# Modulation rows of an encoder block: broadcast from DRAM in place of diagonals and products with ones

## The edit

Pairs 1 and 2 of the conditioning product are no longer turned into columns. VectorE adds their part of `b_ada` (loaded ahead, equal on 32 partitions each) to the product's rows where they lie, for the expert scale also `(1 + scale) * g_ffn`, and one row of each group of 32 is written to a small DRAM tensor `rows_dram`. Three DMAs with a partition stride of zero read the gate, scale and shift rows back onto 128 partitions, and two more read the experts' gate onto 64. The diagonals on GpSimd and VectorE, their products with ones and the copies on ScalarE go. ScalarE waits for the writes before its first exponential, since the attention overwrites the rows' buffer. The semaphores' declarations are left out below.

```diff
@@ -64,6 +64,7 @@
     acc_dram = nc.dram_tensor("acc_dram", (2 * S + 2 * SLOTS, HALF), F32).ap()
     h2_dram = nc.dram_tensor("h2_dram", (4 * S, QUART), F32).ap()
     bias_dram = nc.dram_tensor("bias_dram", (HEADS, REL + 1), F32).ap()
+    rows_dram = nc.dram_tensor("rows_dram", (2, 4, HALF), F32).ap()
     skew_dram = nc.dram_tensor("skew_dram", (P, HEADS, REL + 1), F32).ap()
     ctx = ExitStack()
...
@@ -137,6 +137,8 @@
         biasrow = WORK[0:HEADS, 3328:3328 + REL + 1]
         sgw = WORK[:, 4352:4608].rearrange("p (k r) -> p k r", r=32)
         modrow = WORK[:, 4608:5120]
+        addrow = [WORK[:, 5120:5632], WORK[:, 5632:6144]]
+        growrow = WORK[0:64, 5120:5632]
         b1raw = WORK[0:96, 2048:4096]
         b1s = WORK[0:96, 5120:6144].bitcast(BF16)
         b2raw = WORK[0:96, 1024:2048]
...
@@ -365,6 +364,11 @@
             load_ada(0)
             for i, c in enumerate((slice(512, 1536), slice(1536, 2048), slice(0, 512))):
                 sp.dma_start(w_in[:, :, c], win_v[:, :, c]).then_inc(in_win[i], 16)
+            small = A["small_rows"].tensor
+            for pair in range(2):
+                for j in range(4):
+                    sp.dma_start(addrow[pair][32 * j:32 * j + 32, :],
+                                 bass.AP(small, 2 * D + 2 * (pair + 1) * D + 512 * j, [[0, 32], [1, 512]])).then_inc(in_add, 16)
             sp.wait_ge(ada_mm, 1)
             load_ada(1)
             sp.wait_ge(bias_out, 16)
@@ -372,6 +376,11 @@
                 .then_inc(skew_out, 16)
             sp.wait_ge(ada_mm, 2)
             load_ada(2)
+            sp.wait_ge(modrow_ok, 2)
+            sp.dma_start(rows_dram[0, :, :], modrow[0:P:32, :]).then_inc(rows_out, 16)
+            for j in range(2):
+                sp.dma_start(growrow[32 * j:32 * j + 32, :], bass.AP(small, D + 512 * j, [[0, 32], [1, 512]]))\
+                    .then_inc(in_grow, 16)
             sp.wait_ge(proj_mm, 16)
             sp.dma_start(wf.rearrange("p (g d) -> p g d", g=GROUPS), A["w_fourier"].rearrange("l g c d -> c (l g) d"))\
                 .then_inc(in_wf, 16)
@@ -391,12 +400,16 @@
             def load_w2(e, b, n):
                 sp.dma_start(w2b[b][:, 2 * n:2 * n + 2, :], w2_v[:, e, 2 * n:2 * n + 2, :]).then_inc(in_w[b][4 + n], 16)
-            sp.wait_ge(ada_mm, 3)
+            sp.wait_ge(modrow_ok, 3)
+            sp.dma_start(rows_dram[1, :, :], modrow[0:P:32, :]).then_inc(rows_out, 16)
             for n in range(4):
                 load_w1(0, 0, n)
             sp.wait_ge(fy_mm, GROUPS)
             sp.dma_start(w_out[:, 0:KD - 1, :], wout_v[:, 0:KD - 1, :]).then_inc(in_wout[0], 16)
-            sp.wait_ge(row_mm, 3)
+            sp.wait_ge(rows_out, 32)
+            rows = rows_dram.tensor
+            for tile, at in ((gate_row, 0), (scale_row, 2 * D), (shift_row, D)):
+                sp.dma_start(tile, bass.AP(rows, at, [[0, P], [1, D]])).then_inc(in_rows, 16)
             sp.dma_start(wr, wr_v).then_inc(in_wr, 16)
             sp.wait_ge(prob_tr, 16)
             sp.dma_start(w_out[:, KD - 1:KD, :], wout_v[:, KD - 1:KD, :]).then_inc(in_wout[1], 16)
@@ -420,6 +433,10 @@
                 sp.dma_start(h2_v[:, t, :], xn2[:, t, :]).then_inc(h2_out, 16)
             sp.wait_ge(x1_out, 16 * NT)
             load_w1(1, 1, 0)
+            sp.wait_ge(b1_ok, 1)
+            for c in range(2):
+                sp.dma_start(grow[32 * c:32 * c + 32, :], bass.AP(rows, 3 * D + 512 * c, [[0, 32], [1, 512]]))\
+                    .then_inc(in_ggate, 16)
             sp.wait_ge(h2_out, 16 * NT)
             sp.wait_ge(h2_tr, NT)
             load_w1(1, 1, 1)
@@ -468,6 +485,8 @@
             def ada(pair):
+                if pair:
+                    pe.wait_ge(modrow_ok, pair)
                 for k in range(KD):
                     if k % 2 == 0:
                         pe.wait_ge(in_ada[k // 2], 16 * (pair + 1))
@@ -476,15 +495,15 @@
                                          wada[:, k, j * 512:(j + 1) * 512],
                                          start=(k == 0), stop=(k == KD - 1))
                 last.then_inc(ada_mm, 1)
-                pe.wait_ge(modrow_ok, pair + 1)
-                for c in range(4):
-                    last = pe.transpose(bank[7][:, c * P:(c + 1) * P], modrow[:, c * P:(c + 1) * P], ident)
-                last.then_inc(mod_tr, 1)
             pe.wait_ge(sg_ok, 1)
             pe.wait_ge(biasrow_ok, 1)
             pe.wait_ge(prm_ok, 1)
             ada(0)
+            pe.wait_ge(modrow_ok, 1)
+            for c in range(4):
+                last = pe.transpose(bank[7][:, c * P:(c + 1) * P], modrow[:, c * P:(c + 1) * P], ident)
+            last.then_inc(mod_tr, 1)
             pe.wait_ge(xn_ok, NT)
             for j in range(KD):
@@ -549,16 +568,7 @@
                 last.then_inc(fy_mm, 1)
-            def modulation_row(r):
-                pe.wait_ge(diag_ok, r + 1)
-                if r >= 1:
-                    pe.wait_ge(row_ok, r)
-                for c in range(2):
-                    last = pe.matmul(bank[6 + c][:, :], ones, diag[:, c * 512:(c + 1) * 512], start=True, stop=True)
-                last.then_inc(row_mm, 1)
-            pe.wait_ge(mod_ok, 3)
+            pe.wait_ge(modrow_ok, 3)
             pe.wait_ge(fy_ok, GROUPS)
             pe.wait_ge(qk_ok, 8)
             for n in range(16 + 6):
@@ -571,8 +581,6 @@
                         last = pe.matmul(bank[2 * (n % 2) + m][:, :], qk[r, h, qt * P:(qt + 1) * P], qk[r, 4 + h, :],
                                          start=True, stop=True)
                     last.then_inc(score_mm, 1)
-                if 1 <= n <= 3:
-                    modulation_row(n - 1)
                 if n >= 8 and n % 4 == 0:
                     pe.wait_ge(o_sq, n // 4 - 1)
                     pe.matmul(bank[7][:, :], ones, qk[:, n // 4 - 2, :], start=True, stop=True).then_inc(oss_mm, 1)
@@ -592,8 +600,6 @@
                     pe.wait_ge(aT_ok, n - 2)
                     if hh:
                         pe.wait_ge(mixo_ok, hh)
-                    else:
-                        pe.wait_ge(row_ok, 3)
                     for k in range(NT):
                         last = pe.matmul(bank[6][:, :], v[:, k, hh * DV:(hh + 1) * DV],
                                          aT[:, hh % 2, k, :], start=(k == 0), stop=(k == NT - 1))
@@ -736,11 +742,6 @@
                     last.then_inc(down_mm[n], 1)
             pe.wait_ge(table_ok, 1)
-            pe.wait_ge(diag2_ok, 1)
-            for c in range(2):
-                last = pe.matmul(bank[6][32 * c:32 * c + 32, :], ones[:, 0:32], diag2[:, c * 512:(c + 1) * 512],
-                                 start=True, stop=True)
-            last.then_inc(grow_mm, 1)
             slot_gates(range(NT * TOPK)).then_inc(blkg_mm, 1)
             turn_rows(0)
             up(0, 0, 1, False)
@@ -841,6 +842,7 @@
             for g in range(GROUPS):
                 act.wait_ge(fy_mm, g + 1)
                 act.activation(mixT[:, g, :], bank[4 + g % 2][:, :], ACT.Copy).then_inc(fy_ok, 1)
+            act.wait_ge(rows_out, 32)
             for n in range(16 + 6):
                 if n < 16:
                     act.wait_ge(logits_ok, n + 1)
@@ -848,12 +850,6 @@
                         last = act.activation(ebuf[n % 3][:, m, :], ebuf[n % 3][:, m, :], ACT.Exp,
                                               bias=amax[:, n, m:m + 1], accum_out=asum[:, n, m:m + 1])
                     last.then_inc(exp_ok, 1)
-                if 1 <= n <= 3:
-                    row = (gate_row, scale_row, shift_row)[n - 1]
-                    act.wait_ge(row_mm, n)
-                    for c in range(2):
-                        last = act.activation(row[:, c * 512:(c + 1) * 512], bank[6 + c][:, :], ACT.Copy)
-                    last.then_inc(row_ok, 1)
                 if n >= 7 and n % 4 == 3:
                     h = (n - 7) // 4
                     act.wait_ge(pv_mm, h + 1)
@@ -894,8 +890,6 @@
             def copy_y():
                 act.activation(ytmp, bank[4][2 * SLOTS:4 * SLOTS, :], ACT.Copy).then_inc(ytmp_ok, 1)
-            act.wait_ge(grow_mm, 1)
-            act.activation(grow, bank[6][0:2 * SLOTS, :], ACT.Copy).then_inc(grow_ok, 1)
             act.wait_ge(blkg_mm, 1)
             act.activation(gslot[:, :], bank[4][0:2 * SLOTS, 0:UNITS], ACT.Copy).then_inc(gslot_ok, 1)
             act.wait_ge(x_tr, 1)
@@ -967,24 +961,30 @@
             for t in range(NT):
                 dve.tensor_scalar(xn[:, t, :], x[:, t, :], rstd[:, t:t + 1], None, ALU.mult).then_inc(xn_ok, 1)
-            def add_mod(pair):
+            def add_mod():
+                dve.wait_ge(ada_mm, 1)
+                dve.tensor_copy(modrow, bank[6][:, :]).then_inc(modrow_ok, 1)
+                dve.wait_ge(mod_tr, 1)
+                turned = bank[7][:, :].rearrange("p (c j r) -> p j c r", j=4, r=32)[:, :, :, 0]
+                link(dve.tensor_tensor(mod[:, 0:16].rearrange("p (j c) -> p j c", c=4), turned,
```

(58 more changed lines are left out.)

## What the kernel has to compute

```python
mod = silu(c) @ w_ada + b_ada              # one row of 6 * 1024
sh_a, sc_a, gt_a, sh_f, sc_f, gt_f = split(mod, 6)
h = rmsnorm(x, g_mix) * (1 + sc_a) + sh_a
u_f, q, k, v = split(h @ w_in)             # Fourier group, differential attention
mix = concat([fourier_mix(u_f, w_fourier), diff_attention(rmsnorm(q), rmsnorm(k), v, rel_bias)])
x = x + gt_a * (mix @ w_out)
h = rmsnorm(x, g_ffn) * (1 + sc_f) + sh_f
x = x + gt_f * moe(h)                      # top 4 of 32 experts, clamped SwiGLU, 1024 -> 2048 -> 1024
```

## Baseline

| | |
|---|---|
| time, median of 3 | 1550.02 us |
| time of the profiled execution | 1550.75 us |
| its span | 1548.8 us |
| TensorE matmuls busy | 1426.8 us (92%) |
| VectorE, ScalarE, GpSimd busy | 389.7, 272.0, 344.9 us |
| DMA | 476.69 MB, mean 308 GB/s |
| chain that ended last | PE 60%, DMA 33%, ACT 2%, POOL 1%, DVE 1% |

### One profiled run, no edit

One profiled execution on the slowest core, in us unless ns is written; L12 is line 12 of the kernel. 1 busy time (PEld: TensorE's weight loads), 2 busy tenths in 40 slices (PEclk: granted clock), 3 DMA queues, 4 the chain that ended last, 5 costly groups with the idle time before them and its releaser, 6 DMA issues.

```text
span 1548.8 us, 28428 instructions
## 1 busy us (share of the span) xinstructions
PE 1426.8 (92%) x10839; PEld 653.8 (42%) x10840; DVE 389.7 (25%) x901; ACT 272.0 (18%) x562; POOL 344.9 (22%) x594
## 2 busy tenths in 40 slices
PE   5999979897899998799999999999997889999895
PEld 1444445455344443244444444444442334444342
DVE  2110134156222222122222222222221122222121
ACT  2261146311111111011111111111110011111110
POOL 0000030321122222122222222222222122222222
PEclk9999999996899999899999999999999889999897
DMA  9905630427179999996991899999999998599972
GB/s 383 392 1 217 254 147 1 153 82 299 68 293 397 365 410 410 409 411 240 409 408 34 350 410 408 408 385 408 406 411 413 405 412 341 184 405 409 412 299 65
DMA packets 94306, 476.69 MB, mean 308 GB/s; under 512 B 9942, under 2 KB 10670, under 8 KB 58186
## 3 DMA queue, kind: packets, MB, share of 16 engines
q1 hardware_dynamic: 82192, 455.95, 72.3%
q0 software_dynamic: 11616, 20.21, 5.9%
q10 hardware_dynamic: 474, 0.19, 0.1%
HBM read 463.97 MB, written 20.20 MB: 313 GB/s over the span
## 4 chain that ended last, share of the span: by engine, by line
PE 60%; DMA 33%; ACT 2%; POOL 1%; DVE 1%; issue 1%; SPq 0%; POOLq 0%; DVEq 0%; ACTq 0%
PE bank L708 24%; DMA WB<-w 15%; DMA WA<-w 15%; PE bank L733 12%; PE bank L515 7%; PE bank L626 3%; DMA WB<-w_in 2%; PE bank L694 1%; PE bank L717 1%; PE bank L725 1%; PE bank L598 1%; PE bank L475 1%; POOL WB L1219 1%; PE bank L547 1%; PE bank L587 1%
## 5 line engine op out<-in xcount | busy, mean ns | idle before, releaser
L708 PE MATMUL bank<-WA,WORK 128*32 128x512 f32 x3008 | 358.4, 606 | 27.3 <-DMA WA<-w 27.3
L708 PE MATMUL bank<-WB,WORK 128*32 128x512 f32 x2752 | 331.6, 612 | 19.6 <-DMA WB<-w 19.6
L708 PEld LDWEIGHTS bank<-WA,WORK 128*32 128x32 f32 x3008 | 140.7, 111 | 180.8 <-issue 49.9
L708 PEld LDWEIGHTS bank<-WB,WORK 128*32 128x32 f32 x2752 | 131.3, 111 | 159.6 <-issue 39.1
L1265 POOL DMA_INDIRECT acc_dram<-WORK,scur x90 | 131.3, 1459 | 223.4 <-DVE WORK L1184 209.7
L733 PE MATMUL bank<-WA,WORK 128*32 128x512 f32 x1504 | 180.1, 596 | 0.0
L1169 DVE TENSOR_SCALAR WORK<-bank 128x256 f32<-128x256 f32 x90 | 38.2, 425 | 557.0 <-PE bank L708 557.0
L733 PE MATMUL bank<-WB,WORK 128*32 128x512 f32 x1376 | 166.2, 602 | 0.0
L1181 DVE TENSOR_TENSOR WORK<-WORK,bank 64x512 f32<-64x512 f32 x90 | 61.1, 679 | 284.2 <-ACT WORK L895 284.2
L889 ACT ACTIVATE WORK<-bank 128x256 f32<-128x256 f32 x90 | 34.5, 383 | 492.6 <-PE bank L717 492.6
L1244 POOL DMA_INDIRECT WORK<-h_dram,gcur x92 | 97.3, 1057 | 79.9 <-POOL gcur L1253 67.2
(11 more groups left out here) (217 smaller groups left out, 1022.5 us busy)
## 6 DMA issues: line engine op xcount, KB each, us to landing
WA<-w SPq DMA_DIRECT2D x64, 2048.0 KB, 14.7
WB<-w SPq DMA_DIRECT2D x64, 2048.0 KB, 15.6
WA<-w SPq DMA_DIRECT2D x64, 1024.0 KB, 8.0
WB<-w SPq DMA_DIRECT2D x64, 1024.0 KB, 10.2
WA<-w_ada SPq DMA_DIRECT2D x12, 2048.0 KB, 19.5
WB<-w_in SPq DMA_DIRECT2D x1, 4096.0 KB, 36.5
WB<-w_in SPq DMA_DIRECT2D x2, 2048.0 KB, 32.3
WB<-w_out SPq DMA_DIRECT2D x1, 3584.0 KB, 12.8
```

The lines of the kernel that those rows point to most:

```text
L708: last = pe.matmul(bank[0][32 * n:32 * n + 32, :], xgT[:, k % 2, (k // 2) * 32:(k // 2) * 32 + 32], w1[:, k, 512 * n:512 * n + 512], start ...
```

## Measured

New time over old: 0.986, so faster.

The kernel after takes 1527.62 us (median of four runs, 1527.07 to 1533.47) against 1550.45 us before (median of four): 22.8 us less, a ratio of 0.986 with a 95% interval of 0.9833 to 0.9886. The forecast was 1531.5 us with a range of 1527 to 1537, so the time lies in the range, close to its lower edge.

The account below looks back on a forecast made before the run. The prediction took the kernel, where the change acts, to be bound by a chain through TensorE, not DMA. Savings of 12.7 + 2.8 + 3.3 = 18.8 us gave 1531.5 us, range 1527 to 1537.

Parts of the forecast that it names:

- TensorE's wait for GpSimd's diagonals: Head of the attention: without matmuls waiting 4.68 us a row, the fifth score product starts near 208.6, not 221.26; 12.7 us saved.
- Turning the rows: Behind the second and third conditioning products: copy and transposes holding TensorE 1.4 us each time go; 2.8 us saved.
- The gate row of the mixture: Ahead of the gate products: 1.66 us of VectorE diagonals and 1.92 us of TensorE product go; about 3.3 us earlier.
- The additions: Row writes of 8 KB, three 512 KB broadcasts needed near 315 us, a 128 KB gate row far later: small and early.
- a late broadcast as the danger: Broadcasts or row stores queued behind weights hold ScalarE's first exponentials or the residual some 23 us: about 1555 us; slower 0.03.
- a tail that only moves: Behind the router: expert weights load and run relative to the router's end, so the whole tail should move up.

## Review

### Why the prediction was right, and where its sum fell short

**Main cause: TensorE's wait for GpSimd's diagonals.** The forecast said that three row products wait in TensorE's order for diagonals of 4.68 us each, and that 12.7 us go with them. Between the Fourier part and the output product the trace after is 11.28 us shorter (99.80 against 111.08). Put back alone, the diagonals, products and copies cost 11.1 us in that stretch and the kernel took 1538.78 us, against 1526.58 us without them on that chip. With the same work spread over later steps, so that GpSimd had time to build, 8.1 us of the stretch went; what was left over the kernel after, 3.2 us against its first profile and 4.7 against a second one, is the products' own time. Part of the 8.1 us is the clock: TensorE idled for 7.0 us ahead of the three products, and behind the longest wait it ran at the lower of its two levels (granted 0.50), so that the second row product took 3.79 us, where the first took 2.00. The size of 12.7 us was 1.4 too high for the first trace, because the first probabilities took 3.50 us there and not the 1.98 assumed: TensorE had idled for 1.40 us ahead of them and ran them mostly at the lower clock level (granted 0.57 from 201 to 205 us). In a second profile of the same kernel they took 2.05 us, and the stretch was 12.84 us shorter than with the three pieces put back.

**Turning the rows.** Forecast 2.8 us, two times the copy of a row and its transposes on the chain; measured 2.55 us between the traces, since the products behind them took 0.2 us longer each (41.40 against 41.20 us, 1.93 against 1.73). With the transposes put back alone that stretch grew by 3.3 us, 0.7 of it for an operation that the kernel before does not have there.

**The gate row of the mixture.** Forecast 3.3 us, VectorE's eight diagonals and TensorE's product ahead of the gate products; the stretch up to the gate products became 3.41 us shorter, and with the diagonals and product put back alone it grew by 3.6.

**The additions.** Forecast as hidden, with a late broadcast as the danger. The broadcasts landed about 210 us and are read at 300.9; neither they nor the wait for the writes to DRAM appears on the chain.

**The step that missed: a tail that only moves.** The forecast let everything behind the router keep its length, and ended at 18.8 us where 22.8 were measured; the time fell into the range by 0.6 us only. The three terms gave 17.2 us in the traces (2.55, 11.28 and 3.41). The rest came from stretches whose own work the change leaves as it was: -1.33 us in the router, 4.46 from the gate products to the end of the first unit, 0.62 in the residual, and 2.0 over the rest of the expert loop (23.1 of the span less 21.08). Much of that is TensorE's clock. Granted clock by stretch (stretch, length, busy time of each engine, PEclk, DMA share, GB/s), first of the kernel before, around its router and its gate products:

```profile
358.00:362.00 4.00, 3.17 (x14) 2.67 (x14) 3.21 (x14) 0.91 (x2) 0.00 (x0) 0.50 1.00 404
...
390.00:394.00 4.00, 4.00 (x18) 2.95 (x15) 3.17 (x15) 0.59 (x1) 0.00 (x0) 0.50 0.03 12
```

and of the kernel after, at the first probabilities, in the router and at the gate products:

```profile
201.00:205.00 4.00, 4.00 (x20) 3.30 (x18) 1.70 (x9) 2.22 (x7) 0.00 (x0) 0.57 1.02 410
...
344.00:348.00 4.00, 3.84 (x17) 3.31 (x16) 1.90 (x12) 0.12 (x1) 0.00 (x0) 0.50 1.02 398
...
376.00:380.00 4.00, 3.53 (x32) 2.52 (x35) 2.21 (x11) 0.66 (x2) 0.46 (x3) 1.00 0.22 49
```

0.50 is 1.2 GHz and 1.00 is 2.4 GHz. Before, TensorE was busy for only 0.80 of the 4 us from 386, and its gate products then ran partly at 0.50 and took 5.72 us; after, they ran at 1.00 and took 4.19. That this idle decides is not shown: with all three pieces put back TensorE was busy for the same 0.80 of the 4 us from 386, and the gate products took 4.28 us. So that gain did not go with the pieces.

In the router it went the other way, and that came again: sixteen products for the third token tile took 2.28 us before and 3.62 after, 3.62 also in the second profile of the kernel after, and 1.97 with the three pieces back. So this loss came with the removal of the pieces. The last down products of the kernel took 5.18 us before and 3.48 after. That follows no piece: 5.18 stands also with all three back and with the gate's diagonals alone, 3.48 in the other five traces, among them the one with the row products spread, which has every piece. These 1.7 us are most of the 2.0 at the end; as far as the traces show, that they came with the change was luck.

The slower start of the second unit came back with all three put back, 2.67 us in all from the gate products to the end of the first unit; with the products spread, which also has every piece, the second unit's first 48 products took 5.17 us, against 6.85 before and 5.15 after. Part of the slow start is the second gather of token rows, which stands on the chain in all three kernels that have every piece (before, with the products spread, and with all put back) and in none of the others. It took 7.33, 6.90 and 7.30 us in these three; in the other five the transposes that read it start 6.62 us behind its issue, so there it took no longer than that. Why it is slower there was not tried, and how much of the whole rest belongs to the change stays open.

### What to carry to other kernels

Where an engine executes in order, a small product placed between two steps of a pipeline costs the whole wait for its operand: three products of 2 us that waited for 4.7 us builds cost 11.3 us between the first two traces, and 12.8 between a second pair. Look in the chain of waits for a slow engine that appears for a few microseconds several times in a row; before replacing its work, try the same work where its operand has time to be built, which here gave 8.1 us without removing anything. Rows that must be equal on all partitions and are needed 90 us later can go through DRAM while the compute engines are busy.

### What the runs showed of the hardware

- The same program gets different clock levels at the same place. After idles of 0.87 and 1.40 us for the softmax, the same in both profiles of the kernel after, the first probabilities took 3.50 us in one, with 0.57 granted, and 2.05 us in the other, where the whole head ran at 1.00. The chain of the second profile, 192 to 222 us:

```profile
201.34 0.04 issue
201.38 2.05 PE bank L595 x16
203.44 1.06 PE bank L581 x4
```

  The Trainium skill, TensorE: Matmul & The Clock Gate, Part 1, calls the number of matmuls at the lower clock run-variable for one and the same kernel. The traces agree, with 3.50 against 2.05 us. A difference of 1.5 us at one such place is therefore not by itself the effect of a change.
- A product of a 128x128 tile with a column (one value per partition), eight in a row, took 4.68 / 8 = 0.585 us on GpSimd and 1.65 / 8 = 0.206 us on VectorE. The Trainium skill, GPSIMD Engine Reference, 4.1 Engine selection, sends elementwise work on a tile to VectorE, and these rows agree; it also puts one-input operations on GpSimd at roughly line rate, and at this size the measurement differs, with 2.8 times VectorE's time.
